# Four places for the gating tiles, and another order of loads around the merge and the output product

**Profile.** The page is one execution under the profiler, slowest core; times in us unless marked ns, Lnnn a source line. Parts: engine busy times, 40 slices in busy tenths (PEclk is TensorE's granted clock), DMA queues, the critical chain, the costliest instruction groups (busy, mean ns, idle before and its releaser), DMA issues.

```text
span 1741.5 us, 25681 instructions
## 1 busy us (share of the span) xinstructions
PE 1667.8 (96%) x10233; PEld 1560.9 (90%) x10233; DVE 1199.3 (69%) x1612; ACT 694.2 (40%) x1252; POOL 431.4 (25%) x437
## 2 busy tenths in 40 slices
PE   6999989999999999998957999999999999999998
PEld 6999989998999999998946888889999899999997
DVE  5677537666554867545822388888888987777786
ACT  5222224544333333331211355545554544444443
POOL 1021243434055756554660020000003000000001
PEclk9999999999999999999978999999999999999999
DMA  6021212000866666789645035556563544555543
GB/s 196 25 67 46 81 56 54 2 16 22 270 236 220 209 218 211 237 325 335 231 170 193 20 113 183 182 184 193 186 187 123 170 155 148 168 159 170 170 157 122
DMA packets 212722, 270.18 MB, mean 155 GB/s; under 512 B 9946, under 2 KB 168871, under 8 KB 212604
## 3 DMA queue, kind: packets, MB, share of 16 engines
q1 hardware_dynamic: 167720, 189.59, 35.0%
q10 hardware_dynamic: 35604, 44.34, 7.5%
q0 software_dynamic: 9280, 34.61, 5.0%
HBM read 212.47 MB, written 56.04 MB: 154 GB/s over the span
## 4 chain that ended last, share of the span: by engine, by line
PE 54%; DMA 17%; POOL 8%; DVE 4%; issue 2%; ACT 1%; SPq 1%; POOLq 0%; DVEq 0%; ACTq 0%
PE ps L3443 19%; PE ps L3472 18%; DMA ff_sums<-ff_prep 8%; DMA ff_prep<-in_w_up 5%; PE ps L3384 5%; DMA ff_prep<-in_w_down 4%; PE ps L3455 2%; PE ps L1435 2%; PE ps L1458 1%; POOL ff_prep L1999 1%; POOL ff_prep L1997 1%; POOL ff_prep L2001 1%; POOL ff_prep L1992 1%; POOL ff_prep L1990 1%; PE ps L2480 1%
## 5 line engine op out<-in xcount | busy, mean ns | idle before, releaser
L3085 DVE TENSOR_TENSOR w_lo<-ff_raw,w_hi 128x1024 fp32r<-128x1024 f32 x225 | 275.8, 1232 | 70.9 <-ACT w_hi L2873 70.9
L2873 ACT CAST w_hi<-ff_raw 128x1024 fp32r<-128x1024 f32 x225 | 233.6, 1050 | 161.1 <-PE ps L3472 123.8
L3443 PE MATMUL ps<-x_half,w_hi 128*128 128x320 f32 (+1 forms) x832 | 194.0, 304 | 0.5 <-ACT hid L2910 0.5
L2480 PE MATMUL ps<-xn_hi,g_hi 128*128 128x384 f32 x464 | 157.2, 339 | 3.5 <-DVE g_lo L1921 3.5
L2480 PE MATMUL ps<-xn_hi,g_lo 128*128 128x384 f32 x464 | 155.8, 336 | 0.0
L2480 PE MATMUL ps<-xn_lo,g_hi 128*128 128x384 f32 x464 | 155.8, 336 | 0.0
L3443 PE MATMUL ps<-x_half,w_lo 128*128 128x320 f32 (+1 forms) x512 | 155.0, 303 | 0.0
L3443 PEld LDWEIGHTS ps<-x_half,w_hi 128*128 128x128 f32 x832 | 142.2, 189 | 1.8 <-issue 0.9
L3193 DVE TENSOR_TENSOR rows<-ps,rows 128x512 f32<-128x512 f32 x210 | 135.9, 679 | 2.6 <-PE ps L3472 1.8
L1921 DVE TENSOR_TENSOR g_lo<-g_raw,g_hi 128x512 fp32r<-128x512 f32 x91 | 73.8, 817 | 92.0 <-ACT g_hi L1916 91.8
L3472 PE MATMUL ps<-w_hi,hid_hi 128*128 128x512 f32 x280 | 110.8, 396 | 0.6
(11 more groups left out here) (394 smaller groups left out, 4299.4 us busy)
## 6 DMA issues: line engine op xcount, KB each, us to landing
ff_raw<-ff_sums SPq DMA_DIRECT2D x120, 512.0 KB, 3.7
ff_sums<-ff_prep POOLq DMA_DIRECT2D x60, 512.0 KB, 3.9
ff_raw<-in_w_down SPq DMA_DIRECT2D x57, 512.0 KB, 4.2
ff_raw<-in_w_up SPq DMA_DIRECT2D x48, 512.0 KB, 3.7
ff_prep<-in_w_up SPq DMA_DIRECT2D x32, 512.0 KB, 4.5
ff_prep<-in_w_down SPq DMA_DIRECT2D x56, 256.0 KB, 3.5
g_raw<-in_w_in ACTq DMA_DIRECT2D x22, 512.0 KB, 6.9
gates<-gate ACTq DMA_DIRECT2D x16, 576.0 KB, 6.9
```

The costliest lines, as they stand in the source:

```text
L2480: last = nc.tensor.matmul(out, a[:, w_of(c)], x(c), start=(start and n == 0 and m == 0), stop=(stop and n == len(ks) - 1 and m == 2), skip ...
L2873: nc.scalar.copy(hi[slot(t, j)][:, :], raw_of(t, j)).then_inc(hi_done, 1)
L3085: nc.vector.tensor_tensor(lo[s][:, :], raw_of(t, j), hi[s][:, :].bitcast(F32), ALU.subtract).then_inc(lo_done, 1)
L3443: last = nc.tensor.matmul(ps[:, PROD_BANK[i] + m, 0:w], y[s][:, at], x[g][i][:, k], start=(NEW[i] and k == 0 and n == 0), stop=(k == 3 and ...
```

**Old kernel.**

| | us |
|---|---|
| median of three runs | 1746.78 (1746.47 to 1746.82) |
| the profiled execution, its own time | 1743.56 |
| its span in the profile | 1741.5 |
| TensorE busy | 1667.8 (96%) |
| VectorE busy | 1199.3 (69%) |
| ScalarE busy | 694.2 (40%) |
| GpSimd busy | 431.4 (25%) |

**Task.**

```python
xn = rmsnorm(x, norm1_g)
b_a, c_a, x_a, qkv, z, beta, alpha, gate_a, gate_b = split(xn @ w_in)
y_a = (b_a * causal_conv(c_a * x_a)) @ w_a_out
o   = gated_delta_rule(silu(causal_conv(qkv)), beta, alpha)      # chunked, 4 heads of 128
y_b = (rmsnorm(o, onorm_g) * silu(z)) @ w_b_out
h   = x + (sigmoid(gate_a) * y_a + sigmoid(gate_b) * y_b) @ w_o
out = rmsnorm(h + square(relu(rmsnorm(h, norm2_g) @ w_up)) @ w_down, final_g)
```

**Modification.** The z tiles (the gates of branch B's output) get four places instead of two, so SyncE loads all four at once, without waiting for the gating of the first two; ScalarE waits for the gating before it writes gate tiles into two of these places. Residual rows 0 and 1 are loaded by ScalarE's queue in `y` unit 5, and SyncE loads the other rows before it waits for the last sums and loads the gain. In the `y` units ScalarE issues weight loads ahead of the gate loads of later units, and VectorE takes the remainders of branch A's tiles one unit sooner. In the first stage the later row sums on GpSimd wait for the last q/k/v tile and no longer for z evictions.

```diff
                 def summed(out, x, y, op):
-                    if made[0] < TQ:
-                        pool.wait_ge(out_done, 2 * made[0] + 2)
-                    else:
-                        pool.wait_ge(z_evac, made[0] - TQ + 1)
+                    pool.wait_ge(out_done, 2 * min(made[0] + 1, TQ))
...
-        z_gate = [self.at("z_gate", [P, ROWS], F32, h + 18432 + m * TILE) for m in range(2)]
+        z_gate = [self.at("z_gate", [P, ROWS], F32, h + (18432, 9216)[f // 2] + f % 2 * TILE) for f in range(H)]
...
             def z_load(f):
-                if f >= 2:
-                    sp.wait_ge(o_mul, f - 1)
-                sp.dma_start(z_gate[f % 2][:, :], self.z_store[f]).then_inc(z_in[f], 16)
+                sp.dma_start(z_gate[f][:, :], self.z_store[f]).then_inc(z_in[f], 16)
...
-            z_load(0)
-            z_load(1)
+            for f in range(H):
+                z_load(f)
             sp.wait_ge(lo_done, 2)
             load_sum(sp, 2)
-            z_load(2)
-            z_load(3)
             load(sp, 2, 0)
             load(sp, 2, 1)
             for n in range(SETS):
                 prep_load(sp, n)
...
+                    if p == 1:
+                        act.wait_ge(o_mul, H)
...
             act.wait_ge(step_done, PHASE)
-            load_gates(act, "gb", 2)
-            load_gates(act, "gb", 3)
             for i in range(NY):
                 if i + 2 < NY:
                     split_y(act, i + 2)
                 if i + 3 < NY:
                     load_y(act, i + 3)
                 if i == 0:
+                    load_gates(act, "gb", 2)
...
                 if i == 1:
-                    load_gates(act, "ga", 0)
-                    load_gates(act, "ga", 1)
+                    load_gates(act, "gb", 3)
                 if i == 2:
                     for f in range(TA):
                         y_split("ya", f)
+                    load_gates(act, "ga", 0)
+                    load_gates(act, "ga", 1)
...
                 if i == 5:
                     closing.load_wo(act, 2)
+                    closing.load_first_rows(act)
...
             for i in range(NY):
                 if i + 2 < NY:
                     rest_y(dve, i + 2)
-                if i == 3:
-                    for f in range(TA):
-                        y_rest("ya", f)
...
                 merge(i, 1)
+                if i == 2:
+                    for f in range(TA):
+                        y_rest("ya", f)
...
+        def load_first_rows(act):
+            act.wait_ge(self.mid.step_done, self.mid.y_done[3])
+            for r in range(2):
+                load_x(nc.scalar, r)
...
+            sp.wait_ge(mix_lo, KD)
+            for r in (2, 3, 7, 8):
+                load_x(sp, r)
+            sp.wait_ge(lo_done, NU)
+            for r in (4, 5, 6):
+                load_x(sp, r)
             for moved, count in self.sums_stored:
                 sp.wait_ge(moved, count)
             sp.dma_start(gain2[:, :], norm2_g.to_broadcast([P, D])).then_inc(gain_in, 16)
-            sp.wait_ge(mix_lo, KD)
-            for r in (0, 1, 2, 3, 7, 8):
-                load_x(r)
-            sp.wait_ge(lo_done, NU)
-            for r in (4, 5, 6):
-                load_x(r)
```

More of the change, by code:

```diff
@@ L172 @@
 Merging = namedtuple("Merging", "load sync gpsimd split scalar rest vector first_third tensor")
-Closing = namedtuple("Closing", "load_wo sync gpsimd scalar_mix scalar_split scalar vector_mix vector_split vector tensor")
+Closing = namedtuple("Closing", "load_wo load_first_rows sync gpsimd scalar_mix scalar_split scalar vector_mix vector_split vector tensor")
 class Builder:
@@ L2394, in vector @@
                 dve.wait_ge(z_in[f], 32)
-                tensor(o_gated[f], z_gate[f % 2][:, :], o_gated[f], ALU.mult).then_inc(o_mul, 1)
+                tensor(o_gated[f], z_gate[f][:, :], o_gated[f], ALU.mult).then_inc(o_mul, 1)
             rest(dve, 1, "S1")
@@ L2792, in load_wo, with load_x @@
                                 wo_view[:, kp, :, half * 512:(half + 1) * 512]).then_inc(raw_ready[n % 4], 16)
+        def load_x(engine, r):
+            src = x_prompt[0, r * P:(r + 1) * P] if r < RT - 1 else x_sample.rearrange("s t d -> (s t) d")
+            engine.dma_start(rows[:, r, :], src).then_inc(x_first if r < 2 else x_in, 16)
+        def load_first_rows(act):
+            act.wait_ge(self.mid.step_done, self.mid.y_done[3])
+            for r in range(2):
+                load_x(nc.scalar, r)
         def sync(sp):
-            def load_x(r):
-                src = x_prompt[0, r * P:(r + 1) * P] if r < RT - 1 else x_sample.rearrange("s t d -> (s t) d")
-                sp.dma_start(rows[:, r, :], src).then_inc(x_first if r < 2 else x_in, 16)
             def load_unit(t, j):
@@ L3564, in tensor @@
                     down_part(t, n, range(4), True).then_inc(down_done, 1)
-        return Closing(load_wo, sync, gpsimd, scalar_mix, scalar_split, scalar, vector_mix, vector_split, vector, tensor)
+        return Closing(load_wo, load_first_rows, sync, gpsimd, scalar_mix, scalar_split, scalar, vector_mix, vector_split, vector, tensor)
 _INS = ["x_prompt", "x_sample", "state_conv_a", "state_conv_qkv", "state_delta", "norm1_g", "w_in", "conv_a_w",
```

**Outcome.** New time over old: 0.9843, so faster.

| | before | after |
|---|---|---|
| median, us | 1746.80 (4 runs, 1746.47 to 1749.65) | 1719.89 (4 runs, 1718.98 to 1721.27) |
| the profiled execution, us | 1743.56 | 1720.27 |
| its span, us | 1741.5 | 1718.4 |
| TensorE busy, us | 1667.8 | 1664.1 |

The ratio is 0.9843, with a 95% interval of 0.9826 to 0.9860: the change takes 26.9 us off the median and 23.1 us off the span of the profiled execution. The two differ mainly because the profiled execution before lies 3.2 us under its median; what follows is read from the profiled ones.

A forecast was written before the change was run, and what follows sets the result against it. A serial chain of loads, GpSimd sums and stores, not TensorE, was taken to bound the kernel where the change acts. Transposes 26 us sooner gave 1746.8 - 26 = 1721 us; range 1709 to 1734.

The forecast's parts named there:

- go on with the third tile: Output product: TensorE need not stop after two row tiles but does the third, 12.94 us, then waits for the first normalised tile.
- the z tiles' wait: SyncE's queue: without standing from 446.2 to the second pair of z loads, sums' loads start about 448, not 464.09, 16 us sooner.
- 3 of these 16 us would be lost: Chain of weight sums: 13 us of the 16 us survive, since seven rows share the DMA engines with the last sums.
- from the gain's issue to the transposes: Ahead of the first transposes: 8.5 us, as before from the gain's issue to TensorE's restart, so they begin near 913.
- the 5.1 us hole in the branch product: Branch product, where the first branch's remainders are computed late: the hole closes, but TensorE only comes earlier to the same wait.
- loads the first rows some 70 us sooner: ScalarE's queue: residual rows 0 and 1 are loaded some 70 us sooner than before.
- issued 4.1 us later than forecast: SyncE's load of the norm's gain behind the last sums: issued at about 904.5, before at 917.45.
- the 26 us: First transposes: begin near 913 instead of 938.93, a gain of 26 us that should reach the end.

**Why the prediction was right.**

The main cause, outright: the time of the output product hangs on two things. One is the second norm's gain, which is loaded into the place of the GpSimd sums' buffers and so waits for the last of the 60 lots of weight sums, a serial chain of loads, sums and stores. The other is the first two residual rows.

- The change lets the lots start 13.45 us sooner (450.64 us against 464.09). The last load and the last store of the chain are 5.2 us slower, and the gain is issued 8.85 us sooner (908.60 against 917.45).
- It has the rows there early, so that the third row tile is done ahead of the gain and not behind it, which is worth 14 us: with all rows put back behind the gain, 824.08 us lie between the gain's issue and the end, as in the kernel before (824.05), and 809.8 to 811.4 us in the six profiles with early rows.

8.85 and 14.25 make the 23.1 us of the two profiled spans. The forecast was 1721 us, the median 1719.89. Its steps:

- That TensorE would go on with the third tile and then wait for the first normalised tile, so that the gain behind the last sums stays the limit: right. The wait stands at those transposes, 26.5 us long.
- That without the z tiles' wait the lots would start about 448 us, 16 us sooner: the mechanism was right, the size too large. Four places gave 9.5 us, since the two weight loads ahead of the lots then held SyncE's queue for 7.85 us where they had taken 1.82; why they did isn't shown. Another 3.9 us came from a stage that started sooner behind a shorter barrier, which the prediction left out. With two places for the z tiles put back alone the kernel took 1732.05 us, 9 to 12 more than the two medians of the changed kernel.
- That 3 of these 16 us would be lost, as the seven other rows share the DMA engines with the last sums: right in kind, and costlier. The last load of a lot took 5.20 us where it had taken 4.07, the last store 7.02 where it had taken 2.93. With rows 2 to 8 put back behind the gain, rows 0 and 1 still early, the two took 4.17 and 2.92 us again and the kernel 1715.86 us, so loading these seven sooner was a loss of some 5 us in that chain.
- That from the gain's issue to the transposes 8.5 us would pass, as from its issue to TensorE's restart before: too long. It was 5.65 us, since before this stretch held a load of rows, issued behind the gain, and two additions.
- That closing the 5.1 us hole in the branch product only brings TensorE earlier to the same wait: right. With a hole of 8.6 us made there alone, the kernel took 1721.62 us beside 1723.01 us for the changed kernel in the same series.
- That ScalarE loads the first rows some 70 us sooner: mis-sized and without effect; they were issued at 818.14 instead of 917.84, 100 us sooner.

The mechanism was right; that the number fits to 1.2 us is in part luck. The gain was issued 4.1 us later than forecast and the transposes followed 2.85 us faster, and these two errors nearly cancel. In the profiles 24.7 of the 26 us were gained at the transposes and 23.1 at the end. A second series put the changed kernel at 1723.01 us, 23.2 under the kernel before in that series, where the first had 26.9.

What stays open: the old order of the branch products, put back alone, gave 1725.23 us, which is 5.3 us over one median of the changed kernel and 2.2 us over the other. TensorE's time can't be the reason, since its wait for the gain was as long as ever (26.7 us). In its profile the last store of sums began 5.9 us later than in the changed kernel's, but 3.9 us of that were there before the first load that this edit moves, and the rest is no more than the chain's pace varies. Whether the order has a small price of its own isn't settled. Nor was the edit to the row sums, the likely reason of the shorter barrier, put back alone.

**What to carry to other kernels.**

When a long wait is taken away, ask which event the engine meets next and what that one waits for: here 32.7 us of waiting were removed and 26.5 us came back one row tile later, and the worth was one tile's work done in between plus whatever moved the common limit. A serial background chain that some foreground load queues behind can be on the critical path from its first link on, however idle its engines look. Here a start 13.45 us sooner was kept to the last link, though the chain's length of 444 to 457 us in eight profiles means that one profile of each kernel can't tell a few us. And a transfer that is not needed yet should not be issued beside the last link of such a chain: seven row loads made the last load and store here about 5 us longer.

**What the runs showed of the hardware.**

The pace of the lots differs between profiles, also where the order of work is the same. In the changed kernel and the two that differ from it only in the closing loads (all rows, or rows 2 to 8, put back), the order of work is the same up to 818 us, and yet the 46th of the 60 stores of sums began at 803.93, 787.69 and 806.60 us in their profiles, and the last at 901.52, 894.42 and 908.26. Why isn't shown. Four runs of the kernel with rows 2 to 8 put back spread over 9.9 us (1713.88 to 1723.81), while the rest repeats closely: the distance from the gain's issue to the end differs by 1.6 us at most among kernels with early rows.

GpSimd's operations take two lengths. The groups of GpSimd's operations in the changed kernel from 822 to 866 us, and then from 880 to 905 us (line, engine, operation, tiles, shapes, count, busy us, mean ns, idle us before):

```profile
L1994 POOL TENSOR_TENSOR ff_prep<-ff_prep 128x256 f32<-128x256 f32 x4 | 6.7, 1676 | 0.3
L1998 POOL TENSOR_TENSOR ff_prep<-ff_prep 128x256 f32<-128x256 f32 x4 | 6.0, 1492 | 0.3
...
L1994 POOL TENSOR_TENSOR ff_prep<-ff_prep 128x256 f32<-128x256 f32 x4 | 2.9, 730 | 0.3
L1998 POOL TENSOR_TENSOR ff_prep<-ff_prep 128x256 f32<-128x256 f32 x4 | 2.9, 727 | 0.3
```

The same subtraction of 128 by 256 numbers takes 0.73 us in the second stretch and on average 1.5 to 1.7 us in the first. Busy times of all engines in two slices of these stretches (us, then PE, PEld, DVE, ACT, POOL busy with counts, granted clock, DMA share, GB/s) show what differs, VectorE:

```profile
840.00:860.00 20.00, 20.00 (x110) 19.12 (x110) 19.90 (x19) 8.38 (x9) 17.61 (x15) 1.00 0.62 210
...
880.00:900.00 20.00, 7.77 (x35) 6.10 (x33) 0.00 (x0) 0.00 (x0) 12.17 (x18) 0.75 0.66 209
```

VectorE is busy for 19.90 of 20 us in the one and idle in the other, at about the same share of DMA (0.62 and 0.66). The order of start shows the wait (start us, us, engine, line, operation):

```profile
832.95 1.78 DVE L3070 TENSOR_TENSOR w_lo<-wo_raw,w_hi 128x1024 fp32r<-128x1024 f32 x1
...
833.72 1.61 POOL L1994 TENSOR_TENSOR ff_prep<-ff_prep 128x256 f32<-128x256 f32 x1
```

GpSimd's operation of 833.72 us lasts to 835.33, and a VectorE subtraction that reads two tiles runs from 832.95 to 834.73; what is left behind its end is 0.60 us, a little under one undisturbed operation. By the Trainium skill, "SBUF — State Buffer", section "Who interferes with whom", a VectorE instruction with two SBUF inputs and a GpSimd instruction that reads SBUF take a shared port in turn, whole instructions at a time; these rows agree.

The last store of sums took 7.02 us beside the seven rows and 2.92 us without them; between 893 and 912 us the engines moved up to 431 GB/s with the rows under way. By the Trainium skill, "DMA: Bandwidth & Descriptors", section "Queues, rings and completion order", a DMA engine serves its queues in turn, packet by packet, so a store from one queue is slowed by loads of another and not held behind them all; the last of the seven rows was issued at about 896.5 us and landed at about 909.7, while the store, issued at 901.52, landed at 908.54, ahead of it. That agrees, as far as one store can show it.
